# Counting passes with an 8-bit place of their own, and an attention order laid out from other durations

### Which function is being tuned?

```
h = rmsnorm(x, norm1_g)
q, k, v, q_i, k_i, w_i, u_b, v_b, g_a, g_b = split(h @ w_in)
score = sum over 16 heads of w_i * relu(q_i . k_i)        # causal
sel = top_k(score, 256)                                   # per query
p = softmax(q . k[sel] * scale + bias[dist]);  out_a = p @ v[sel]
out_b = gelu(u_b) * spatial(rmsnorm(gelu(v_b)))
x = x + (sigmoid(g_a) * (out_a @ w_pa) + sigmoid(g_b) * (out_b @ w_pb)) @ w_out
x = x + (silu(h2 @ w_gate) * (h2 @ w_up)) @ w_down        # h2 = rmsnorm(x, norm2_g)
```

### What was edited?

The 16 counting passes of tiles 6 to 1 write their compare results, which nothing reads, as uint8 to 2 KB at a place of its own (`hits8`, a part of `acc` that is unused after tile 7) in place of the mask buffer `m01`; the wait for the transposes of the tile before moves from the first counting pass to the write of the mask. ScalarE's reads of gate units are no longer put into the order where the unit's matmuls end: they are held, and put where the modelled ScalarE is free, or ahead of the next unit that takes the same bank. The modelled durations have other values. No matmul is added or taken away.

```diff
@@ Fill.unit
             if i0 == 0:
                 b = o.take()
+                if o.gates:
+                    o.gates.bank_wanted(b)
...
+                elif kind == 'gate':
+                    o.gates.hold(u)
                 else:
-                    if kind == 'gate':
-                        o.gate_place(u)
                     o.add('out', u=u)
@@ Attention
-        ready = self.run('PE', 0.08 + 0.25 * wc / 512, max(self.pool[b] for b in banks))
+        ready = self.run('PE', 0.05 + 0.25 * wc / 512, max(self.pool[b] for b in banks))
...
-            ev, t = self.choose(ready, 0.26 + 0.43 * wc / 512, 0.21 + 0.54 * wc / 512,
+            ev, t = self.choose(ready, 0.22 + 0.40 * wc / 512, 0.21 + 0.54 * wc / 512,
...
-        t = self.run('PE', 0.25 + 0.25 * wc / 512, ready)
+        t = self.run('PE', 0.08 + 0.25 * wc / 512, ready)
...
-            self.run('DVE', 0.15 + Sk / 960.0 + 0.9, self.acc_t[k])
+            self.run('DVE', 0.35 + Sk / 960.0 + 0.9, self.acc_t[k])
...
-        if self.bis[0] == 0 and k < 7 and (k + 1) not in self.turned:
+        if self.bis[0] == NIT and k < 7 and (k + 1) not in self.turned:
             return False
         it = self.bis.pop(0)
         if it < NIT:
-            o.add('halve', k, it, o.cnt['mtr'])
-            self.run('DVE', 0.75 + Sk / 960.0, self.turned.get(k + 1, 0.0))
+            o.add('halve', k, it)
+            self.run('DVE', 0.92 + Sk / 960.0)
         else:
-            o.add('mask', k)
-            self.masked[k] = self.run('DVE', 0.45 + Sk / 1920.0)
+            o.add('mask', k, o.cnt['mtr'])
+            self.masked[k] = self.run('DVE', 0.45 + Sk / 1920.0, self.turned.get(k + 1, 0.0))
...
-        t = self.run('PE', 0.06 * (j1 - j0), max(self.masked[k], self.pool[b]))
+        t = self.run('PE', 0.08 * (j1 - j0), max(self.masked[k], self.pool[b]))
...
-        t = self.run('PE', 0.1 * (g1 - g0), self.pool[b])
-        t = self.run('ACT', 0.26 + 0.107 * (g1 - g0), max(t, self.pt_t[n % 3]))
+        t = self.run('PE', 0.07 * (g1 - g0), self.pool[b])
+        t = self.run('ACT', 0.23 + 0.107 * (g1 - g0), max(t, self.pt_t[n % 3]))
...
-        t = self.run('PE', 0.1 * (g1 - g0), r)
+        t = self.run('PE', 0.07 * (g1 - g0), r)
...
+    def hold(self, u):
+        self.held.append((u, self.t['PE'] + 0.9))
+
+    def read_gate(self):
+        o = self.o
+        u, done = self.held.pop(0)
+        i = self.place(u)
+        o.add('out', u=u)
+        o.opens(u.bank, 'gate')
+        t = self.run('ACT', 0.6, max(done, self.store_t[i]))
+        self.store_t[i] = t + 3.8
+        self.store(u)
+
+    def bank_wanted(self, b):
+        while any(u.bank == b for u, _ in self.held):
+            self.read_gate()
+
+    def read_gates(self):
+        late = self.o.at.get('qi1_used')
+        while self.held:
+            u, done = self.held[0]
+            i = 0 if late is None else (1 + u.k % 4)
+            if max(done, self.store_t[i]) > self.t['ACT'] + 0.3:
+                return
+            self.read_gate()
...
-        self.t['PE'] += 0.2157 * cost
+        self.t['PE'] += 0.2157 * cost + (0.0 if self.dense else 0.08)
...
+            self.read_gates()
             while self.t['DVE'] <= self.t['PE'] + BIS_AHEAD and self.bisect_step():
                 pass
@@ build
+        hits8 = R(165.5, 2 * KB, U8)
@@ vector_engine
-                    k, it, turned = p
+                    k, it = p
                     Sk = 256 * (k + 1)
-                    q.wait_ge(H['mtr'], turned)
-                    link(e.tensor_scalar(out=m01[:, 0:Sk], in0=acc[k % 2][:, 0:Sk], scalar1=cMid, scalar2=None, op0=ALU.is_ge,
+                    hits = m01 if k == 7 else hits8
+                    link(e.tensor_scalar(out=hits[:, 0:Sk], in0=acc[k % 2][:, 0:Sk], scalar1=cMid, scalar2=None, op0=ALU.is_ge,
                                          op1=ALU.add, accum_out=cCnt))
...
-                    k = p[0]
+                    k, turned = p
                     Sk = 256 * (k + 1)
+                    q.wait_ge(H['mtr'], turned)
```

More of the change, by code:

```diff
@@ L10 @@
 BF16 = mybir.dt.bfloat16
+U8 = mybir.dt.uint8
 AF = mybir.ActivationFunctionType
@@ L58, in __init__ @@
         self.at = {}
+        self.gates = None
     def add(self, kind, *p, **f):
@@ L175, in piece @@
                 b = o.take()
+                if o.gates:
+                    o.gates.bank_wanted(b)
                 r = o.up('normed_unit') - 1 if kind in NORMED else 0
-                box['u'] = Unit(kind, o.n, b, o.bank_open[b], blk, p, r, o.cnt[kind], mms)
+                held = len(o.gates.held) if kind == 'gate' else 0
+                box['u'] = Unit(kind, o.n, b, o.bank_open[b], blk, p, r, o.cnt[kind] + held, mms)
                 o.n += 1
@@ L192, in piece @@
                         o.up('pb')
-                if after:
+                if after and kind != 'gate':
                     after(u)
@@ L395, in __init__ @@
         self.c_done = set()
+        self.dense = False
+        self.held = []
+        self.store_t = [0.0] * 5
     LAT = 0.2
@@ L401, in run @@
         self.t[eng] = t
+        if eng == 'PE':
+            self.dense = False
         return t
@@ L633, in otr @@
         free = o.bank_open[b]
-        t = self.run('PE', 0.5, max(self.oat_t, self.pool[b]))
+        t = self.run('PE', 0.6, max(self.oat_t, self.pool[b]))
         ev, t = self.choose(t, 1.02, 0.69, 0.0)
@@ L647, in fill_step @@
         cost = d.step()
-        self.t['PE'] += 0.2157 * cost
+        self.t['PE'] += 0.2157 * cost + (0.0 if self.dense else 0.08)
+        self.dense = True
         if 2 not in self.pool and d.pos > d.marks['q0'] and not d.late:
@@ L655, in fill_step @@
                     self.run('DVE', 0.75, self.t['ACT'])
-            elif s.kind == 'out':
+            elif s.kind == 'out' and s.u.kind != 'gate':
                 self.run('ACT', 0.6, self.t['PE'])
@@ L728, in place @@
         return i
-    o.gate_place = place
     for (g, c2, blk) in bl['gate']:
@@ L732, in plan_attention @@
             for n in range(2):
-                fm(d, 'gate', (g, 2 * c2 + cc, n), blk, after=store)
+                fm(d, 'gate', (g, 2 * c2 + cc, n), blk)
     o.add('cneg')
     att = Attention(o, d)
+    att.place, att.store = place, store
+    o.gates = att
     att.lay_out()
+    o.gates = None
     d.run()
```

### Where does the old version spend its time?

How to read it: one execution, slowest core, us unless ns; L and a number is a source line. 1 busy time by engine, 2 the same in 40 slices (tenths; PEclk the granted TensorE clock), 3 DMA queues, 4 the chain that set the end, 5 groups by cost and what they waited for, 6 DMA issues and landing times.

```text
span 2132.6 us, 31777 instructions; the slowest of 8 cores (2116.5 to 2132.6 us)
## 1 busy us (share of the span) xinstructions
PE 2047.6 (96%) x12102; PEld 1067.1 (50%) x12102; DVE 711.3 (33%) x1327; ACT 602.1 (28%) x1058; POOL 129.9 (6%) x249
## 2 busy tenths in 40 slices
PE   4999999998999899999999799999999999999999
PEld 3894443344454444844478544444444444444444
DVE  2523213888878770037632501111021111000112
ACT  3634555887776541320000500000000000000000
POOL 0000000100000000000000000000000000000000
PEclk9999999999999999999999999999999999999999
DMA  8650358663343446835995244444344444444554
GB/s 218 184 90 13 59 105 135 99 90 81 75 104 86 110 118 154 194 60 122 254 235 114 48 79 79 71 72 75 75 78 75 85 72 73 78 79 79 109 114 114
DMA packets 77060, 221.53 MB, mean 104 GB/s; under 512 B 15024, under 2 KB 17712, under 8 KB 72560
## 3 DMA queue, kind: packets, MB, share of 16 engines
q0 software_dynamic: 35280, 137.33, 38.2%
q1 hardware_dynamic: 41632, 82.16, 11.9%
HBM read 328.20 MB, written 29.88 MB: 168 GB/s over the span
## 4 chain that ended last, share of the span: by engine, by line
PE 82%; DVE 8%; DMA 5%; issue 3%; ACT 2%; DVEq 0%; POOL 0%; ACTq 0%; SPq 0%; POOLq 0%
PE ps L1131 62%; PE ps L1142 14%; DVE arena L1522 3%; DMA arena<-w_in 2%; PE ps L1190 1%; DMA gscr<-arena 1%; DVE arena L1558 1%; PE ps L1235 1%; PE ps L1163 1%; PE ps L1202 1%; DMA arena<-escr 1%; DMA arena<-w_out 1%; PE ps L1221 1%; DVE arena L1418 1%; ACT arena L1281 1%
## 5 line engine op out<-in xcount | busy, mean ns | idle before, releaser
L1131 PE MATMUL ps<-arena 128*128 128x512 bf16 (+2 forms) x8256 | 1567.8, 348 | 7.2 <-DMA arena<-w_in 3.1
L1131 PEld LDWEIGHTS ps<-arena 128*128 128x128 bf16 (+1 forms) x8256 | 797.2, 98 | 687.3 <-issue 40.9
L1142 PE MATMUL ps<-arena 128*128 128x512 bf16 x1408 | 304.2, 379 | 2.0 <-DVE arena L1642 2.0
L1395 ACT ACTIVATE arena<-ps 128x512 f32<-128x512 f32 x88 | 52.6, 598 | 688.9 <-PE ps L1131 688.9
L1642 DVE TENSOR_TENSOR arena<-ps,arena 128x512 bf16<-128x512 f32 x88 | 60.8, 691 | 540.2 <-PE ps L1131 540.2
L1142 PEld LDWEIGHTS ps<-arena 128*128 128x128 bf16 x1408 | 137.6, 98 | 168.6 <-issue 3.0
L1522 DVE TENSOR_SCALAR_CACHE_REDUCE arena<-arena 128x2048 bf16<-128x2048 f32 (+6 forms) x112 | 172.7, 1542 | 5.9 <-DVE arena L1525 0.3
L1321 ACT ACTIVATE arena<-ps,arena 128x512 bf16<-128x512 f32 (+1 forms) x271 | 159.2, 658 | 37.0 <-PE ps L1190 35.8
L1649 DVE TENSOR_TENSOR arena<-arena,ps 128x512 f32<-128x512 f32 x64 | 44.0, 687 | 262.1 <-PE ps L1142 262.1
L1281 ACT ACTIVATE arena<-arena 128x2048 bf16<-128x2048 f32 x24 | 45.8, 1906 | 232.3 <-DVE arena L1636 223.1
L1341 ACT ACTIVATE arena<-ps,arena 128x512 bf16<-128x512 f32 (+1 forms) x160 | 95.9, 656 | 42.8 <-PE ps L1221 42.6
(11 more groups left out here) (105 smaller groups left out, 797.3 us busy)
## 6 DMA issues: line engine op xcount, KB each, us to landing
arena<-w_in POOLq DMA_DIRECT2D x96, 512.0 KB, 8.7
arena<-w_gate POOLq DMA_DIRECT2D x44, 512.0 KB, 7.1
arena<-w_up POOLq DMA_DIRECT2D x44, 512.0 KB, 6.4
arena<-x_perm SPq DMA_DIRECT2D x16, 1024.0 KB, 6.6
gscr<-arena SPq DMA_DIRECT2D x64, 256.0 KB, 3.1
arena<-gscr SPq DMA_DIRECT2D x64, 256.0 KB, 8.8
arena<-w_down POOLq DMA_DIRECT2D x16, 1024.0 KB, 7.5
arena<-x_perm SPq DMA_DIRECT2D x32, 256.0 KB, 15.3
```

What stands on the lines that cost most here:

```text
L1131: ins = e.matmul(out, lhs(c), rhs(c), start=(c == 0), stop=(c == u.mms - 1))
L1142: ins = e.matmul(psb[tt], aT[:, f0 + c, tt * 128:(tt + 1) * 128], slot[:, c, :], start=(f0 + c == 0), stop=(f0 + c == 21))
```

### How fast was the old version?

| what | value |
|---|---|
| time, median of 3 | 2130.93 us |
| profiled execution, its own time | 2134.15 us |
| its span, slowest core (core 3) | 2132.6 us |
| spans of all cores | 2116.5 to 2132.6 us |
| granted TensorE clock, all cores | 0.994 to 0.998 |
| TensorE matmul busy | 2047.6 us (96%) |
| VectorE busy | 711.3 us (33%) |
| ScalarE busy | 602.1 us (28%) |

### What was predicted before the run?

The prediction took TensorE, busy 96% of the span, to bound the kernel; about 11 us of its attention waits and 2 us of clock would come back, 2131 - 13 = 2118 us, range 2099 to 2136 us.

### Did it help?

Change in run time: -1.4%.

The changed kernel takes 2101.34 us (median of 4, 2099.48 to 2105.07). The ratio to the kernel before is 0.9864 with a 95% interval of 0.9852 to 0.9877: about 29 us less. The profiled execution has a span of 2100.2 us on its slowest core (core 7), against 2132.6 us (core 3) before; lines and windows are of a run's slowest core unless another is named.

What follows compares the result with a forecast made beforehand.

Steps and rivals of the forecast that it cites:

- VectorE frees no time on its own: In the attention: VectorE, the busiest helper, wins nothing by itself, since fill that doesn't run beside it runs after it.
- The 8-bit result leaves the counting pass as long as it was: VectorE's counting pass over 1792 float32 scores stays at 2073 ns, taken to be set by reading float32.
- The ceiling: Most the new order could win in the attention: 25.0 us of waits plus 5.1 us of clock, 30.1 us.
- TensorE's four largest waits: TensorE's stalls in the attention that bound the gain: 12.2 + 6.1 + 3.5 + 3.2 = 25.0 us.
- 5.1 us of lower clock: TensorE's lower clock after stalls in two attention stretches costs about 1.8 us and 3.3 us, 5.1 us together.
- 11 us of the waits: Share of TensorE's 25.0 us of attention waits expected back, somewhat under half: about 11 us.
- 2 us of the clock: Share of the 5.1 us lost to TensorE's lower clock in the attention that was expected back: about 2 us.
- the halvings freed from the transposes: In the attention, a tile's halvings no longer wait for the previous tile's transposes, giving VectorE work; no size of its own.
- Held gate reads could keep the two fill banks closed: Strongest way to a slower kernel: half of 64 units wait for a 606 ns read, TensorE loses 19 us, about 2150 us.

### Why the gain was forecast in the right direction and at less than half its size

**The main cause.** The time was won by the new modelled durations alone. With them alone in the kernel before, the ratio was 0.984 (0.982 to 0.9859); the 8-bit results in a place of their own alone gave 1.0004, the held gate reads alone 0.9996, and the changed kernel with the old durations 1.0012. Python lays out the order ahead by a clock for each engine. The old values charged TensorE too much and VectorE too little, so in the layout TensorE seemed busy with the attention where on the chip it stood waiting, and matmuls of the input projection were kept back. They then ran behind the attention: 55.2 us of them before the change, 22.4 us after it, with the attention's end hardly moved (800.6 and 801.3 us on the slowest cores).

The trace shows that the new values are nearer to the chip. Lines of TensorE, then of VectorE, from the kernel after in order of time (start, duration, line):

```profile
560.21 0.40 PE L1246 MATMUL ps<-arena 128*32 128x512 bf16 x4
560.54 0.28 PE L1234 MATMUL ps<-arena 64*128 64x256 bf16 x2
...
564.76 0.40 PE L1265 MATMUL ps<-arena 128*128 128x128 bf16 x4
565.00 0.81 PE L1175 MATMUL ps<-arena 128*128 128x512 bf16 x3
```

```profile
737.08 1.00 DVE L1567 TENSOR_SCALAR_CACHE_REDUCE arena<-arena 128x768 uint8<-128x768 f32 x1
738.01 0.08 DVE L1567 DVE_READ_ACCUMULATOR arena<-arena 128x1 f32 x1
738.20 0.15 DVE L1569 TENSOR_SCALAR arena<-arena 128x1 f32<-128x1 f32 x1
738.46 0.22 DVE L1570 SCALAR_TENSOR_TENSOR arena<-arena 128x1 f32<-128x1 f32 x1
738.80 1.01 DVE L1567 TENSOR_SCALAR_CACHE_REDUCE arena<-arena 128x768 uint8<-128x768 f32 x1
```

A sum over heads (four matmuls, L1246) lets the next start after 560.54 - 560.21 = 0.33 us. The old value for it was 0.25 + 0.25 = 0.50 us, the new one is 0.08 + 0.25 = 0.33 us. Four key blocks of q.k (four matmuls, L1265) let the next start after 0.24 us; the old value was 0.40 us, the new one is 0.28 us. A halving over 768 scores comes round in 738.80 - 737.08 = 1.72 us; the old value was 0.75 + 768/960 = 1.55 us, the new one is 1.72 us. Over 112 halvings the last error alone is 112 x 0.17 = 19 us.

What counts for a layout is the distance from start to start: the four blocks are listed with a duration of 0.40 us, but the next matmul starts after 0.24 us. The Trainium skill, "TensorE: Matmul & The Clock Gate" (section "Wait — 56ns, not 53.3ns?"), gives 55.6 ns from start to start for 128 columns and 215.7 ns for 512 at the full clock. By that, as an estimate, the four blocks would take 0.22 us, and the trace agrees within 0.02 us; the gate units of 16 matmuls behind the attention end 3.45 us apart, 216 ns each.

**Point by point.**

- *TensorE bounds the kernel, and VectorE frees no time on its own: fill that doesn't run beside it runs after it.* Right, and shown most plainly by the kernel before with nothing but the 8-bit results in a place of their own, which frees VectorE from waiting for the transposes: the attention ended 12 us earlier (785.8 for 798.0 us on core 7), the fill behind it grew from 55.1 to 63.8 us, and the time didn't move beyond its interval (ratio 1.0004).
- *The 8-bit result leaves the counting pass as long as it was.* The length held: 2074 for 2073 ns over 1792 scores. The reason given, that reading float32 sets it, fell: a comparison of 2048 float32 scores without a count takes 1285 ns, the counting pass over them 2345 ns.
- *The ceiling is 25.0 us of TensorE's four largest waits and 5.1 us of lower clock, 30.1 us in all.* Too low, because it was read from single rows. Over the whole attention, 420 to 810 us, TensorE stood still for 32.2 us on the core that was read (core 3); the lower clock showed in three stretches of 30 us (0.94, 0.94 and 0.89), 6.9 us by the same reckoning. That makes 39.1 us. The clock's part is that core's own: on core 7 of the same execution one stretch was low (0.94), 1.8 us.
- *Somewhat under half comes back: 11 us of the waits and 2 us of the clock, 13 us in all.* This is the step that was mis-sized. The ratio says 29 us. The 11 us had no row behind it, the new durations had no term of their own in the sum, and the part that the forecast did describe, the halvings freed from the transposes, brought nothing alone (1.0004). Of the four waits only 3.1 of 25.0 us are left, and new ones take part of that back (3.8 us for an exp, 2.0 us for gate reads); in all, the standstill fell by 32.15 - 11.44 = 20.7 us. The clock's loss, 6.9 us before, is now 0.10 x 30 + 0.01 x 30 = 3.3 us, 3.6 us less. These two are 24.3 of the 32.1 us by which the next stage begins earlier.

  The starts of the products with v show 6.9 us more: for each of them, take the time from the start of the matmul before it, less that matmul's columns at 216 ns for 512, less the standstill already counted. This adds up to 13.3 us before and 6.4 us after (on the eight cores 13.2 to 13.6 and 5.5 to 6.5 us). Waits as short as these lie inside the listed matmuls, whose ends the profile models.

  So far the slowest cores were compared, 3 before and 7 after. With core 7 in both, the next stage begins 29.4 us earlier; the standstill fell by 18.1 us and the short waits by 6.9 us, while the clock's loss grew from 1.8 to 3.3 us. About 6 us stay open there, and the 2 us of the clock came back only in the comparison of different cores. The rows for a better sum were there: a halving came round in more time than the layout charged for it, four key blocks in less, and how much fill was left behind the attention could be read from the same trace.
- *Held gate reads could keep the two fill banks closed, for about 2150 us.* It didn't happen: TensorE waits for gate reads twice, 2.0 us in all.
- *2118 us, between 2099 and 2136 us.* 2101.34 us lies inside, near the lower end. That the gain of 29 us nearly equals the ceiling of 30.1 us is chance: the ceiling left out part of what TensorE lost, and part of what it lost is still there.

The forecast looked for what the change takes off the waits one by one. The gain is better read as a balance: TensorE's work in the stage is fixed, the attention ended between 782 and 808 us on the slowest cores of all the kernels tried, and whatever fill isn't done before that end is added behind it. The Trainium skill, "Perfetto Trace Analysis" (section "Optimization Strategy"), puts it so that kernels whose most-contended engine changes over time can gain by interleaving those regimes. Here 152 fill matmuls moved from behind the attention into it, 32.8 us at 0.216 us each.

**Open.** TensorE's new values alone gave a ratio of 0.9866 and VectorE's alone 0.9929; which single value matters most wasn't tried, nor were ScalarE's values alone. The durations alone (0.984) may be a little better than the whole change (0.9864), but the intervals meet.

### What carries over to other kernels?

Where an order is laid out ahead of time, take each duration from start to start in the trace, and check the sum: changes of 0.02 to 0.2 us to single durations, each used many times, were worth 1.6% of this kernel. Before forecasting a change in a stage with filler work, read when the stage's own chain ends and how much filler is left behind it; a part that only shortens the chain moves filler from beside to behind and can win nothing: here the chain ended 12 us earlier at a ratio of 1.0004. When a change has several parts, run each alone: here two of three were worth nothing alone, though both did in the trace what they were made for.

### What was not expected of the hardware?

A comparison with a count is much slower than one without. In the kernel before, the mask write over 2048 float32 scores takes 1285 ns, the counting pass over the same scores 2345 ns (groups by form, 380 to 1200 us):

```profile
L1522 DVE TENSOR_SCALAR_CACHE_REDUCE arena<-arena 128x2048 bf16<-128x2048 f32 x16 | 37.5, 2345 | 1.7
...
L1533 DVE TENSOR_SCALAR arena<-arena 128x2048 bf16<-128x2048 f32 x1 | 1.3, 1285 | 0.1
```

So reading float32 isn't what sets the counting pass: both operations read the same scores and write bf16. From 512 to 2048 scores the counting pass grows from 743 to 2345 ns, 1.04 ns a score, and the mask write from 487 to 1285 ns, 0.52 ns a score. What sets the counting pass was not tried.
